# Gates, running sums, diagonal and low-rank product of the gated heads rearranged in a two-block fp32 kernel

### Which function is being tuned?

```python
def gate_log(r, w, b):                       # r: tokens x 16, the low-rank product
    return jax.nn.log_sigmoid((r @ w + b).astype(jnp.float32)) / GLA_TAU      # 1/16

def step(s, inp):                            # gla_chunked
    qc, kc, vc, lac = inp
    g = jnp.cumsum(lac, axis=-2)
    diff = g[..., :, None, :] - g[..., None, :, :]
    decay = jnp.exp(jnp.where(lower, diff, -jnp.inf))
    scores = jnp.einsum('bhik,bhjk,bhijk->bhij', qc, kc, decay)
    o = (jnp.einsum('bhij,bhjv->bhiv', scores, vc)
         + jnp.einsum('bhik,bhkv->bhiv', qc * jnp.exp(g), s))
    ...

# even_mixer
la_f = to_heads(gate_log(rf, w_gf, b_gf), GLA_DK)
la_b = to_heads(gate_log(rb, w_gb, b_gb), GLA_DK)
o_f, s_f = gla_chunked(qh, kh, vh, la_f, s0_f)
o_b, s_b = gla_chunked(flip_seq(qh), flip_seq(kh), flip_seq(vh), flip_seq(la_b), s0_b)
o = rms_norm(o_f + flip_seq(o_b), gla_norm_w)
```

### Which lines change?

The gates of head h+1 (product, absolute value, exponential, logarithm) are computed amid the levels of head h, in TensorE's transpose banks instead of `AB`; those of head 0 amid the second half of the queries. Two heads' running sums lie in two places (`arena` and `macc`), so that two half-width additions can be one over a pair of halves. The zeros of the other two sums come from GpSimd. The diagonal is an elementwise product on GpSimd, summed by ScalarE and spread on the identity by GpSimd. The low-rank product takes both parts of its weights as one 64-wide operand, two matmuls per tile instead of three, with the two parts added after it; the second one runs between the two query groups.

```diff
@@ block.gpsimd
+            def head_ready(hd):
+                if hd:
+                    pool.wait_ge(once("sums_ready"), 9 * hd)
+                else:
+                    pool.wait_ge(psum_free, G_BLOCK1 + 2 * R_KV + R_Q + 2)
+                nc.gpsimd.memset(SF, 0.0)
+                nc.gpsimd.memset(PB_, 0.0).then_inc(once("sums_ready"), 1)
+                if hd:
+                    pool.wait_ge(once("go_ready"), hd)
+                c = slice(GD * hd, GD * hd + GD)
+                tmp = pa[:, 1024:1536].rearrange("p (t n) -> p t n", t=TT)
+                nc.gpsimd.tensor_tensor(tmp, ar(8192, TT, D)[:, :, c], Kf[:, :, c], ALU.mult).then_inc(once("diagonal"), 1)
+                pool.wait_ge(once("diagonal_sum"), hd + 1)
+                for j in range(TT):
+                    ins = nc.gpsimd.tensor_scalar(pa[:, 1024 + P * j:1024 + P * j + P], ident[:], st[:, 54 + j:55 + j],
+                                                  2 * GD ** -0.5, ALU.mult, ALU.mult)
+                ins.then_inc(once("at_added"), 1)
@@ block.scalar
+            def decay_abs(hd):
+                act.wait_ge(mod_summed, 8)
...
+                for d in range(2):
+                    bank, m = u.take()
...
+                    ins = nc.scalar.activation(decays(hd)[:, 512 - 512 * d:1024 - 512 * d], bank.rearrange("p a b -> p (a b)"), ACT.Abs)
+                link(ins)
+            def decay_exp(hd):
+                link(nc.scalar.activation(decays(hd), decays(hd), ACT.Exp, scale=-1.0))
+            def decay_ln(hd):
+                nc.scalar.activation(decays(hd), decays(hd), ACT.Ln, bias=1.0).then_inc(once("ln_ready"), 2)
+            def beside_q(n):
+                if n == 8:
+                    low_rank_part(2)
+                if n == 10:
+                    low_rank_high(2)
+                if n == 13:
+                    decay_abs(0)
+                if n == 14:
+                    decay_exp(0)
+                if n == 15:
+                    decay_ln(0)
+            split_pairs(act, split_hi, R_LAT0 + R_KV, 1, evac_to(8192, 0, 2048), beside=lambda i, n: beside_q(n))
...
-                T = ar(12288, 1024)
-                act.wait_ge(once("z_ready"), z0 + 2 * hd + 2)
-                act.wait_ge(once("la_ready"), z0 + 2 * hd)
-                for d in range(2):
-                    ins = nc.scalar.activation(T[:, 512 * d:512 * d + 512], AB[d][:, :], ACT.Abs)
-                link(ins)
-                link(nc.scalar.activation(T, T, ACT.Exp, scale=-1.0))
-                nc.scalar.activation(T, T, ACT.Ln, bias=1.0).then_inc(once("ln_ready"), 2)
+                act.wait_ge(once("diagonal"), hd + 1)
+                for j in range(TT):
+                    d = pa[:, 1024 + GD * j:1024 + GD * j + GD]
+                    ins = nc.scalar.activation(d, d, ACT.Copy, accum_out=st[:, 54 + j:55 + j])
+                ins.then_inc(once("diagonal_sum"), 1)
                 for n in (4, 5):
                     split_step(act, split_hi, R_G, HEAD_STEPS * hd + n)
                 for v, b in enumerate(LEVELS + [128]):
...
-                    act_exp(halves(EQ, b)[:, :, 1, :], halves(PF, b)[:, :, 1, :])
-                    act_exp(halves(EQ, b)[:, :, 0, :], halves(SB_, b)[:, :, 0, :])
+                    act_exp(EQ.rearrange("p (n w b) -> p w n b", w=2, b=b),
+                            half_pair(sums_of[hd % 2], first_of[hd % 2], 512 + b, b))
                     act_exp(halves(EK, b)[:, :, 0, :], halves(SF, b)[:, :, 0, :])
                     act_exp(halves(EK, b)[:, :, 1, :], halves(PB_, b)[:, :, 1, :]).then_inc(once("exp_ready"), 1)
                     split_step(act, split_hi, R_G, HEAD_STEPS * hd + START + v + 2)
...
+                    if hd + 1 < GH and v == 3:
+                        decay_abs(hd + 1)
+                    if hd + 1 < GH and v == 4:
+                        decay_exp(hd + 1)
...
+                if hd + 1 < GH:
+                    decay_ln(hd + 1)
@@ block.vector
+            def decay_logs(hd):
+                dve.wait_ge(once("ln_ready"), 8 + 2 * hd + 2)
+                for d in range(2):
...
+                    nc.vector.scalar_tensor_tensor(out=dst, in0=bank.rearrange("p a b -> p (a b)"), scalar=0.0, in1=dst,
+                                                   op0=ALU.min, op1=ALU.subtract).then_inc(bank_free(m), 1)
...
-                nc.vector.memset(SF, 0.0)
-                nc.vector.memset(PB_, 0.0).then_inc(once("sums_ready"), 1)
...
-                for j in range(TT):
-                    ins = nc.vector.scalar_tensor_tensor(out=ATd[:, j, :], in0=AB[0][:, P * j:P * j + P], scalar=2.0,
-                                                         in1=ident[:], op0=ALU.mult, op1=ALU.mult)
-                ins.then_inc(added, 1)
...
-                        nc.vector.tensor_tensor(sf[:, :, 0, :], sf[:, :, 0, :], pf[:, :, 1, b - 1:b].to_broadcast(shape), ALU.add)
-                        nc.vector.tensor_tensor(pb[:, :, 1, :], pb[:, :, 1, :], sb_[:, :, 0, 0:1].to_broadcast(shape), ALU.add)\
+                        outer = half_pair(arena, P_PB + b, P_SF - P_PB - b, b)
+                        nc.vector.tensor_tensor(outer, outer, edge_pair(run, first, 511 + 2 * b, b), ALU.add)\
                             .then_inc(once("outer_sums"), 1)
...
-                        nc.vector.tensor_tensor(pf[:, :, 1, :], pf[:, :, 1, :], pf[:, :, 0, b - 1:b].to_broadcast(shape), ALU.add)
-                        nc.vector.tensor_tensor(sb_[:, :, 0, :], sb_[:, :, 0, :], sb_[:, :, 1, 0:1].to_broadcast(shape), ALU.add)\
+                        inner = half_pair(run, first, 512 + b, b)
+                        nc.vector.tensor_tensor(inner, inner, edge_pair(run, first + b, 511, b), ALU.add)\
                             .then_inc(once("sums_ready"), 1)
...
                 for n in (12, 13):
                     split_step(dve, split_lo, R_G, HEAD_STEPS * hd + n)
                 if hd + 1 < GH:
-                    dve.wait_ge(once("go_done"), hd + 1)
+                    decay_logs(hd + 1)
@@ block.tensor
             def low_rank(n):
                 pe.wait_ge(once("wr_ready"), 1)
-                o = AB[1][0:32, 0:TOK]
+                o = AB[1][0:64, 0:TOK]
                 for kt in range(KT):
-                    nc.tensor.matmul(o, wrh[:, kt, :], xth[:, kt, :], start=kt == 0, stop=False)
-                    nc.tensor.matmul(o, wrl[:, kt, :], xth[:, kt, :], start=False, stop=False)
-                    last = nc.tensor.matmul(o, wrh[:, kt, :], xtl[:, kt, :], start=False, stop=kt == KT - 1)
+                    nc.tensor.matmul(o, wr[:, kt, :], xth[:, kt, :], start=kt == 0, stop=False)
+                    last = nc.tensor.matmul(o, wr[:, kt, :], xtl[:, kt, :], start=False, stop=kt == KT - 1)
                 last.then_inc(once("r_ready"), 1)
...
-            product_pairs(pe, R_LAT0 + R_KV, G_BLOCK1 + 2 * R_KV, 1)
-            low_rank(2)
-            low_rank_ready(2)
-            modulation_columns(0, 6, (0,))
-            pe.wait_ge(mod_cols, MOD_COLS[7])
+            for n in range(2 * SLOTS):
+                g = n // SLOTS
+                if n % SLOTS == 0:
+                    pe.wait_ge(psum_free, G_BLOCK1 + 2 * R_KV + g + 1)
+                slot_product(pe, R_LAT0 + R_KV + g, n % SLOTS, g)
+                if n == 2:
+                    modulation_columns(0, 6, (0,))
+                if n == 7:
+                    pe.wait_ge(mod_cols, MOD_COLS[7])
+                    low_rank(2)
+                if n == 12:
+                    low_rank_ready(2)
+                    head_gates(0)
             pe.wait_ge(psum_free, G_BLOCK1 + 2 * R_KV + R_Q + 2)
...
+                gate_step(HEAD_STEPS * hd)
+                gate_step(HEAD_STEPS * hd + 1)
+                gate_step(HEAD_STEPS * hd + 2)
+                gate_step(HEAD_STEPS * hd + 3)
                 if hd:
                     pe.wait_ge(once("go_done"), hd)
-                for d in range(2):
-                    for dc in range(2):
-                        a = GD * (hd % 2) + P * dc
-                        last = nc.tensor.matmul(AB[d][:, 256 * dc:256 * dc + 256], gate_split[2 * d + hd // 2][:, a:a + P],
-                                                rt_split[:, :], start=True, stop=True)
-                    last.then_inc(once("z_ready"), 1)
-                gate_step(HEAD_STEPS * hd)
-                gate_step(HEAD_STEPS * hd + 1)
-                turned(pe, u.n - 1)
-                turned(pe, u.n)
-                pe.wait_ge(once("la_ready"), 8 + 2 * hd + 2)
-                for v in range(-1, 8):
+                for v in range(8):
...
-                    n = HEAD_STEPS * hd + START + v
-                    for n in ([n - 1, n] if v < 0 else [n]):
-                        gate_step(n)
+                    gate_step(HEAD_STEPS * hd + START + v)
+                    if hd + 1 < GH and v == 1:
+                        head_gates(hd + 1)
```

(88 more changed lines are left out.)

54 lines of the change are left out of this document (25 added, 29 removed).

### What does the profiler show before the change?

How to read it: one execution, slowest core, us unless ns; L and a number is a source line. 1 busy time by engine, 2 the same in 40 slices (tenths; PEclk the granted TensorE clock), 3 DMA queues, 4 the chain that set the end, 5 groups by cost and what they waited for, 6 DMA issues and landing times.

```text
span 1725.7 us, 22328 instructions
## 1 busy us (share of the span) xinstructions
PE 1684.4 (98%) x8100; PEld 1393.9 (81%) x8100; DVE 1336.4 (77%) x1805; ACT 890.8 (52%) x1353; POOL 142.0 (8%) x202
## 2 busy tenths in 40 slices
PE   9999999999999999999999999999999999999996
PEld 7888888888888888878877878778777778878885
DVE  7978878879778878687966877778876978667766
ACT  6447564455465734555844456655534364444432
POOL 1100000001000000011211200000101101110000
PEclk9999999999999999999999999999999999999998
DMA  8856545658655545689977933334959869887663
GB/s 322 328 200 205 173 160 160 205 192 305 230 183 183 173 156 195 236 279 357 336 253 228 359 118 122 123 123 147 326 183 332 306 233 318 280 260 228 223 203 111
DMA packets 110466, 390.60 MB, mean 226 GB/s; under 512 B 16204, under 2 KB 17116, under 8 KB 108732
## 3 DMA queue, kind: packets, MB, share of 16 engines
q1 hardware_dynamic: 74944, 268.99, 44.6%
q0 software_dynamic: 27856, 101.19, 19.0%
q10 hardware_dynamic: 7566, 19.08, 3.1%
HBM read 385.02 MB, written 4.19 MB: 226 GB/s over the span
## 4 chain that ended last, share of the span: by engine, by line
PE 84%; DVE 8%; ACT 4%; issue 2%; DMA 2%; ACTq 0%; SPq 0%; DVEq 0%
PE L L340 23%; PE L L342 23%; PE L L341 23%; PE TP L444 3%; DVE wl L293 2%; DMA stage<-in_w_stream 1%; PE AB L1884 1%; PE AB L1976 1%; ACT wh L272 1%; PE TP L1989 1%; PE AB L2281 1%; PE AB L2212 1%; PE AB L1979 1%; DVE arena L1525 1%; PE AB L1980 1%
## 5 line engine op out<-in xcount | busy, mean ns | idle before, releaser
L340 PE MATMUL L<-wh,xth 128*128 128x512 f32 (+1 forms) x1948 | 788.6, 405 | 8.7 <-DVE wl L293 5.9
L293 DVE TENSOR_TENSOR wl<-stage,wh 128x1024 fp32r<-128x1024 f32 x504 | 612.0, 1220 | 228.1 <-ACT wh L272 227.1
L272 ACT ACTIVATE wh<-stage 128x1024 fp32r<-128x1024 f32 x504 | 530.0, 1057 | 495.3 <-PE L L342 352.8
L342 PE MATMUL L<-wh,xtl 128*128 128x512 f32 (+1 forms) x1948 | 762.1, 391 | 0.0
L341 PE MATMUL L<-wl,xth 128*128 128x512 f32 (+1 forms) x1948 | 761.0, 391 | 0.0
L340 PEld LDWEIGHTS L<-wh,xth 128*128 128x128 f32 x1948 | 368.3, 189 | 86.4 <-DVE wl L293 10.2
L342 PEld LDWEIGHTS L<-wh,xtl 128*128 128x128 f32 x1948 | 367.8, 189 | 78.3
L341 PEld LDWEIGHTS L<-wl,xth 128*128 128x128 f32 x1948 | 368.6, 189 | 74.5 <-issue 4.1
L617 DVE SCALAR_TENSOR_TENSOR macc<-mstage,scols,macc 128x1024 f32<-128x1024 f32 x240 | 306.8, 1278 | 4.8 <-DMA mstage<-in_w_mod 4.0
L646 POOL DMA_DIRECT2D mstage<-in_w_mod x192 | 138.9, 723 | 1435.8 <-DVE macc L617 1002.3
L716 ACT ACTIVATE pa<-pa,st 128x128 f32<-128x128 f32 x96 | 43.1, 450 | 71.3 <-DVE st L1227 36.5
(11 more groups left out here) (233 smaller groups left out, 1325.8 us busy)
## 6 DMA issues: line engine op xcount, KB each, us to landing
stage<-in_w_stream SPq DMA_DIRECT2D x504, 512.0 KB, 4.7
mstage<-in_w_mod POOLq DMA_DIRECT2D x192, 512.0 KB, 6.3
arena<-in_ctx ACTq DMA_DIRECT2D x1, 2048.0 KB, 12.9
x_kept<-X ACTq DMA_DIRECT2D x1, 2048.0 KB, 9.9
X<-x_kept ACTq DMA_DIRECT2D x1, 2048.0 KB, 11.7
arena<-in_b_ada ACTq DMA_DIRECT2D x2, 1024.0 KB, 11.3
arena<-in_ln_g ACTq DMA_DIRECT2D x2, 1024.0 KB, 9.8
X<-in_x SPq DMA_DIRECT2D x3, 512.0 KB, 8.7
```

The lines of the kernel that those rows point to most:

```text
L272: nc.scalar.activation(wh[:, s % SPLITS].rearrange("p a b -> p (a b)"), stage[:, s % RING, :], ACT.Copy).then_inc(hi_ready, 1)
L293: nc.vector.tensor_tensor(wl[:, s % SPLITS].rearrange("p a b -> p (a b)"), stage[:, s % RING, :], wh[:, s % SPLITS].rearrange("p a b -> p ...
L340: nc.tensor.matmul(o, xh, w[0], start=start, stop=False, skip_group_check=True)
L342: last = nc.tensor.matmul(o, xl, w[0], start=False, stop=True, skip_group_check=True)
```

### How long did it take before?

| what | value |
| --- | --- |
| timed, median of 3 runs | 1728.97 us (1727.98 to 1729.22) |
| the profiled execution, its own time | 1727.48 us |
| span of the profile | 1725.7 us |
| TensorE busy | 1684.4 us, 98% |
| VectorE busy | 1336.4 us, 77% |
| ScalarE busy | 890.8 us, 52% |
| GpSimd busy | 142.0 us, 8% |
| 1050 to 1100 us (within the heads): TensorE, VectorE, ScalarE busy | 47.62, 42.03, 30.02 us of 50 |
| 985 to 1000 us (just before the heads): TensorE busy, granted clock, DMA share | 13.45 us of 15, 0.93, 0.69 |

### Did it help?

New time over old: 0.9965, so close to no change.

| what | before | after |
| --- | --- | --- |
| timed, median of 11 runs each | 1728.97 us | 1720.92 us |
| ratio after to before, 95% interval | | 0.9965 [0.9954, 0.9976] |
| span of the profile | 1725.7 us | 1718.7 us |
| from the start of the first head's transposes to the end of the heads | 205.4 us | 195.6 us |
| one head in the steady part | 51.2 us | 48.4 us |

A forecast was written before the change was run, and what follows sets the result against it. The prediction had the kernel alternate between TensorE's work and VectorE's longer chain per level. Heads -12.4, context stage -1.9 and end of queries +1.3 gave -13 us: 1716 us, 8 times in 10 between 1708 and 1725.

The forecast's parts named there:

- The head's gain: Gated heads: about 46.3 us per head, 3.1 us less, 12.4 us for four.
- the forecast's 1.61: Start of each gated head: the 1.61 us wait for the gates ahead of the first level is removed.
- TensorE arrive just as the factors do: First level of a head: ScalarE's second split waits for TensorE's second slot, so the factors come with no lead.
- 49.4: Gated heads of the kernel before: a head was said to take 49.4 us.
- 44.9: Gated heads of the kernel before: TensorE's own work per head without the diagonal, counted at 44.9 us.
- 0.13 us per level: Levels of a head: four half-width additions become two full-width ones, with VectorE at 3.98 us instead of 4.11.
- 0.69 for twice 0.42 us: VectorE's additions in a level: one full-width addition takes 0.69 us in place of two half-width ones of 0.42 us each.
- The diagonal's products: Each gated head: removing the diagonal's eight products from TensorE saves 0.9 us.
- 1.9 us in the context stage: Context stage: the low-rank product shrinks from 48 to 32 matmuls at 0.117 us, saving 1.9 us.
- The stall at the end of the queries: Before the first head: ScalarE's split (1.06), logarithm with table load (2.3) and eviction (1.2) stall TensorE about 5 us.
- +1.3 us: End of the queries: the new stall cancels the gain there, the clock's dip stays as it is; net 1.3 us slower.
- The strongest way to a slower time: Heads: ScalarE's gates and GpSimd's part add over 4 us a head, with a stall of 8 us or more: 1733 us.

### Why was the prediction half right?

The main cause of the measured outcome: the four gated heads take 195.6 us instead of 205.4, 9.8 less, and 5.6 us are given back ahead of them in the profiles, 3.4 in the context stage and 2.2 at the end of the queries. That leaves 4.2 us. Another 2.8 us of the spans' difference of 7.0 come from dips of the clock in a stretch ahead of the changed code, above all one that only the profile before has. Timed, 0.35% (about 6 us, with an interval of 4 to 8) was left of the 13 us forecast; how the 2 us between the 4.2 of one pair of profiles and the 6 of the timed runs arise stays open, and over the whole span the dips take about as much in both profiles (12.0 and 12.2 us of full clock). Of the 8.8 us between 13 and 4.2, the context stage makes 5.3 (1.9 less forecast, 3.4 more measured), the heads 2.6 (12.4 against 9.8), and the end of the queries 0.9 (1.3 against 2.2).

- **The head's gain, 3.1 us forecast, 2.8 measured (51.2 to 48.4 us).** Right in mechanism and nearly in size. On TensorE's timeline of the second head the wait ahead of the first level fell from 1.61 to 0.51 us (1.1 of the forecast's 1.61), the diagonal's products went (0.9), and what the eight levels take beyond 3.62 us each fell from 1.95 to 1.32 us (0.6, where 0.8 was forecast). The forecast had TensorE arrive just as the factors do; it arrives 0.51 us early. The terms that the prediction names, 1.61, 0.9 and 0.8, add up to 3.3 and not to its 3.1. The base was misread: a head of the kernel before takes 51.2 us, not the 49.4 that were stated, and TensorE's own work is larger than the 44.9 by as much. Four times 49.4 is the way from the first head's start only to the products of the last head's last level, at 1194.9 us. The difference doesn't rest on the base.
- **Where it comes from.** With the merged additions split again a head took 49.3 us, so they are worth 0.9 us of the 2.8: VectorE runs without a gap through the levels that hold a weight slot, and each pair saves 0.07 us by its starts. The prediction had this as 0.13 us per level, which VectorE's rows confirm (4.06 against 3.93). The durations that it named for it, 0.69 for twice 0.42 us, would give 0.30 a level; the starts (0.34 us from a half-width one to the next, 0.60 from a full one) give 0.14. The remaining 1.9 us come with the gates' chain and other work taken off the head's start, VectorE's two clears (0.48 us each) and the diagonal's masks among it. No run isolates its parts, it is the difference.
- **The diagonal's products, counted at 0.9 us a head, are worth nothing where they stand now.** With the eight products put back on TensorE the head took 48.40 us against 48.42. The sum took them off TensorE's own work, but in the changed head VectorE and ScalarE set the pace, and TensorE has that much slack. What the diagonal cost VectorE wasn't put back.
- **Amid the levels or after them is the same.** With the next head's absolute value and exponential at the end of the levels a head took 48.3 us, and ScalarE was still idle for 3.25 us before the next one.
- **The failed step: "1.9 us in the context stage".** The first low-rank product has 16 matmuls less, and the prediction took them as 1.9 us less time, as if TensorE's own work bound that stage. In the profiles the stretch from the short wait near 765 us to the context's first gates became 3.4 us longer (65.65 to 69.04). TensorE waits there 3.4 us for weights and 0.9 us for VectorE; the kernel before waits for neither. The weight stream shares the DMA engines with the modulation weights, 2 MB of stored output and the gate weights, and ScalarE, which splits the slots, stands idle for up to 6.9 us until one lands. In all five traces with the shorter product and the store TensorE waits for weights in the stretch, 1.65 to 3.4 us; with the 16 matmuls put back 0.2 us was left and the kernel was no slower (0.9955 of the time before, against 0.9965, intervals overlapping); with the 2 MB store left out the stretch took 64.07 us without a wait, which is about 65.65 less 1.9. So the time that the shorter product sets free goes into waiting for the weight stream. The traces show this; the timed runs are too coarse for it, as the kernel without the store came out at 0.9953 [0.9936, 0.9969]. Why the stretch comes out longer, and not merely equal, is known in part. Of the 3.4 us, 0.9 is the wait for VectorE, which has the new addition of the two low-rank parts (0.42 us) just ahead; the rest isn't settled. The same stretch took 67.3 to 70.7 us in the six traces with the change that keep the store, two of them with a dip of the clock in it, and 65.65 in the one trace before. Between 770 and 815 us the engines moved 364 GB/s before, 345 in the changed kernel and 326 without the store, at a DMA share of 1.02, 0.98 and 0.97. The Trainium skill, "DMA: Bandwidth & Descriptors", section "Bandwidth", measures 341 GB/s for a 1 MB transfer and 425 for 16 MB on one core, issued from GpSimd; the means of this mix of 512 KB slots and larger pieces are near the lower of the two, but from 690 to 695 us the same engines moved 399 GB/s before and 403 after, so they are no ceiling.
- **The stall at the end of the queries, about 5 us forecast, 4.57 measured.** Right, and made of the terms that were named: split 1.06, table load 1.28, logarithm 1.06, eviction 1.07 us. What was mis-sized is its cost net of the gain, put at +1.3 us with an unchanged dip of the clock. From the context's gates to the first head the profile is 2.2 us longer. The stall, a wait of 0.20 us and head 0's four gate products (0.6) came in, and 16 matmuls (1.9) and waits of 1.29 and 0.26 us went, which makes 1.9 of it. The dip is longer too: the granted clock in the first 5 us of head 0 is 0.57, where before it was 0.79 and 0.87 in the two windows around it, so head 0 gains 1.4 us and not 2.8 (51.9 to 50.5). With the gates two slots earlier that window was back at 1.00, head 0 took 48.5 us, and from the column sums ahead of the stall to the second head it was 3.1 us less, but the timed ratio stayed at 0.9966, so this cost is seen in the trace only.
- **The range.** 1708 to 1725 us held the time, 1720.92. The ratio of all runs puts the change at 6 us of the 13, less than half; the medians put it at 8. The range held because it was wide to the slow side and because the heads, the largest term, came near their size; in the context stage the sign was wrong. The strongest way to a slower time, ScalarE's added work lengthening the levels (stated as 1733 us; four heads by 4 us and 3 us more of stall would be 1735), didn't occur: the levels that carry it are 3.81 and 3.93 us long, among others of 3.88.

### What carries over to other kernels?

Before a matmul is taken off TensorE, look at the weight stream of that very stretch. Here slots landed late while a 2 MB store ran beside it, and 1.9 us less of work turned into 1.65 to 3.4 us of waiting. The DMA share alone doesn't tell: it was 1.02 in the kernel before and 0.97 without the store, and TensorE waited in neither. In a loop where several engines take turns, find the one without gaps (here VectorE, 3.93 us a level against 3.62 of TensorE); what shortens its chain counted, and so did taking work off the start of the head, while eight matmuls moved off TensorE earned nothing. And when work is moved out of a gap between stages, look at what the gap was hiding: here a logarithm and an eviction then stood bare, 4.57 us of wait, and the granted clock fell to 0.57 behind them.

### What did the runs show of the hardware?

- TensorE's clock falls to half at places that differ between profiles of near-identical kernels. The dip between 695 and 700 us in the kernel before is missing in the changed one with the same code there. By the granted clock of the windows one such dip takes 1.7 to 3.5 us of full clock, which can be more than half of the effect studied here, so single spans of kernels can't be compared to better than that.
- Many dips lie at the end of a column sum or right behind it, 32 matmuls of one column each that take 3.6 us at the full clock. At the one near 464 us the clock fell in all eight traces, at the one near 334 in six, and at the one near 692 in five.
- Others lie behind a wait of TensorE. Ahead of the first head it waited 4.57 us in six traces with the change, and around the wait's end the granted clock fell to between 0.50 and 0.80 in a window of 5 us; with a wait of 2.26 us it stayed at 1.00. In the kernel before, which has a wait of 1.29 us and 16 one-column matmuls there, it fell to 0.79. In the context stage it fell behind single waits of 3.18 and 3.36 us (0.73 and 0.50), and not in the five traces with the change whose waits there were 2.44 us or shorter.
- In the changed kernel a table load took 1.28 us, and the function behind it started at once (996.62 + 1.28 = 997.90, the logarithm at 997.91). The Trainium skill, "ScalarE: Activation LUTs", section "What ACT_TABLE_LOAD costs", adds a drain of about 1.38 us to each switch; here the measurement decides, and none is seen.
- A full-width VectorE operation (512 elements a partition) costs 0.60 us by its starts, and two half-width ones 0.67: joining them saves 0.07 us a pair, and no penalty shows for the broadcast operand and the pair of halves in two tensors.
